# Hyena mixer: the value transposes moved behind the filter transform, and the spectrum products taken frequency block by frequency block

**Trace summary.** The page is one execution under the profiler, slowest core; times in us unless marked ns, Lnnn a source line. Parts: engine busy times, 40 slices in busy tenths (PEclk is TensorE's granted clock), DMA queues, the critical chain, the costliest instruction groups (busy, mean ns, idle before and its releaser), DMA issues.

```text
span 2220.3 us, 31627 instructions
## 1 busy us (share of the span) xinstructions
PE 2089.5 (94%) x13233; PEld 1641.6 (74%) x13233; DVE 1163.3 (52%) x1961; ACT 865.4 (39%) x1416; POOL 157.9 (7%) x225
## 2 busy tenths in 40 slices
PE   4999999999999989999999999997959999898998
PEld 2756567777777767766468878875947899788997
DVE  2332552655666566647164665755661645526454
ACT  2442334433333453231253333344632544515444
POOL 0000110102101100010010210111200000000000
PEclk8999999999999999999999999998579999999999
DMA  6335341545535546442153443444584555314553
GB/s 258 133 111 183 133 152 42 197 147 172 178 119 187 180 172 216 165 135 103 57 170 106 130 136 100 141 134 162 233 305 145 190 189 175 123 58 153 189 184 102
DMA packets 227243, 342.14 MB, mean 154 GB/s; under 512 B 9590, under 2 KB 190625, under 8 KB 224860
## 3 DMA queue, kind: packets, MB, share of 16 engines
q1 hardware_dynamic: 216064, 310.27, 40.8%
q0 software_dynamic: 10320, 29.58, 4.6%
q10 hardware_dynamic: 716, 0.26, 0.0%
HBM read 317.66 MB, written 24.51 MB: 154 GB/s over the span
## 4 chain that ended last, share of the span: by engine, by line
PE 87%; DVE 7%; ACT 2%; DMA 2%; issue 1%; SPq 0%; POOL 0%; ACTq 0%; DVEq 0%
PE bank L956 21%; PE bank L957 20%; PE bank L958 20%; PE bank L819 4%; PE bank L397 3%; PE bank L864 3%; PE bank L2475 2%; PE bank L1724 1%; PE bank L1351 1%; PE bank L637 1%; DMA arena<-mod_w 1%; PE bank L2057 1%; PE bank L627 1%; PE bank L495 1%; DVE arena L710 1%; DVE arena L721 1%
## 5 line engine op out<-in xcount | busy, mean ns | idle before, releaser
L956 PE MATMUL bank<-h_hi,w_hi 128*128 128x512 f32 (+1 forms) x1480 | 512.0, 346 | 11.8 <-DVE h_lo L725 11.2
L957 PE MATMUL bank<-h_lo,w_hi 128*128 128x512 f32 (+1 forms) x1480 | 504.4, 341 | 0.0
L958 PE MATMUL bank<-h_hi,w_lo 128*128 128x512 f32 (+1 forms) x1480 | 504.4, 341 | 0.0
L917 DVE TENSOR_TENSOR w_lo<-ring,w_hi 128x1024 fp32r<-128x1024 f32 (+1 forms) x282 | 323.8, 1185 | 284.6 <-ACT w_hi L910 284.5
L956 PEld LDWEIGHTS bank<-h_hi,w_hi 128*128 128x128 f32 x1480 | 283.0, 191 | 50.8 <-DVE h_lo L725 15.3
L910 ACT ACTIVATE w_hi<-ring 128x1024 fp32r<-128x1024 f32 (+1 forms) x282 | 274.0, 1019 | 102.0 <-PE bank L958 100.2
L958 PEld LDWEIGHTS bank<-h_hi,w_lo 128*128 128x128 f32 x1480 | 283.0, 191 | 32.0 <-issue 0.2
L957 PEld LDWEIGHTS bank<-h_lo,w_hi 128*128 128x128 f32 x1480 | 283.3, 191 | 29.2 <-issue 0.2
L956 PE MATMUL bank<-g_hi,w_hi 128*128 128x512 f32 (+1 forms) x704 | 241.1, 342 | 0.0
L957 PE MATMUL bank<-g_lo,w_hi 128*128 128x512 f32 (+1 forms) x704 | 236.9, 337 | 0.0
L958 PE MATMUL bank<-g_hi,w_lo 128*128 128x512 f32 (+1 forms) x704 | 236.7, 336 | 0.0
(11 more groups left out here) (328 smaller groups left out, 2959.7 us busy)
## 6 DMA issues: line engine op xcount, KB each, us to landing
ring<-ffn_w SPq DMA_DIRECT2D x120, 1024.0 KB, 5.1
mod_ring<-mod_w SPq DMA_DIRECT2D x88, 1024.0 KB, 6.8
ring<-ffn_w SPq DMA_DIRECT2D x16, 768.0 KB, 4.6
ring<-hy_w_in SPq DMA_DIRECT2D x12, 1024.0 KB, 5.3
arena<-mod_w SPq DMA_DIRECT2D x8, 1024.0 KB, 17.3
s_in_weights<-arena POOLq DMA_DIRECT2D x32, 256.0 KB, 3.3
s_out_weights<-arena POOLq DMA_DIRECT2D x16, 512.0 KB, 3.4
arena<-s_in_weights SPq DMA_DIRECT2D x8, 1024.0 KB, 10.9
```

The lines of the kernel that those rows point to most:

```text
L917: last = unit.tensor_tensor(self.lo[:, i % SPLIT, c:c + w], self.w.slot(i)[:, c:c + w], self.hi[:, i % SPLIT, c:c + w].bitcast(F32), ALU.s ...
L956: nc.tensor.matmul(o, w[0], v[0], start=first, stop=False)
L957: nc.tensor.matmul(o, w[0], v[1], start=False, stop=False)
L958: return nc.tensor.matmul(o, w[1], v[0], start=False, stop=last)
```

**Timings so far.**

- median of 3 runs: 2221.0 us (2220.44 to 2222.09)
- the profiled execution: 2222.09 us, span 2220.3 us
- mean granted TensorE clock: 0.965
- PE / PEld / DVE / ACT / POOL busy: 94% / 74% / 52% / 39% / 7%
- the chain that ended last: PE 87%, DVE 7%, ACT 2%, DMA 2%, issue 1%
- the stage from the taps to the output projection: 965 to 1058.6 us of the span

**Reference program.**

```python
def hyena_seq(h, w_in, b_in, conv_w, conv_b, filt, skip, w_out, b_out):
    n = h.shape[1]
    u = short_conv(h @ w_in + b_in, conv_w, conv_b)
    chunks = jnp.split(u, HYENA_ORDER + 1, axis=-1)
    gates, v = chunks[:-1], chunks[-1]
    kf = jnp.fft.rfft(hyena_kernel(n, *filt), n=2 * n, axis=0)
    for o, g in enumerate(reversed(gates[1:])):
        v = v * g
        vf = jnp.fft.rfft(v.astype(f32), n=2 * n, axis=1)
        y = jnp.fft.irfft(vf * kf[None, :, o, :], n=2 * n, axis=1)[:, :n]
        v = (y + v.astype(f32) * skip[o].astype(f32)).astype(h.dtype)
    return (v * gates[0]) @ w_out + b_out
```

**Modification.** The transposes of `v` go from ahead of the filter transform to behind it and behind the modulation place "mid 1", with ScalarE's copies to `vt`. The modulation places "mid 2" and "mid 3" go from behind the transforms of their sequence to ahead of them. The four units of a sequence are taken in the order frequency block, then channel half, instead of the reverse, and the inverse transform waits for all four products instead of two (first four channel blocks) and four.

```diff
--- before.py
+++ after.py
@@ -1666,53 +1666,51 @@
                                      start=True, stop=True).then_inc(self.t_summed, 1)
 
                 mods.tensor(pe, (self, "mid", 0))
-
+                pe.wait_ge(self.t_mixed, 2)
+                pe.wait_ge(self.loaded2, 32)
+                for n in range(8):
+                    part, fb, half = n // 4, n // 2 % 2, n % 2
+                    if n >= 4:
+                        pe.wait_ge(self.k_moved, n - 3)
+                    for t in range(2):
+                        last = nc.tensor.matmul(bank[n % 4][:, :], self.cs[:, part, t, fb * P:(fb + 1) * P],
+                                                self.sd[:, part, t, half * 512:(half + 1) * 512], start=(t == 0), stop=(t == 1))
+                    last.then_inc(self.k_summed, 1)
+
+                pe.wait_ge(self.t_folded, 2)
+                for c in range(KD):
+                    last = nc.tensor.matmul(bank[5][:, c:c + 1], self.absh[:, 0, c * P:(c + 1) * P], ones[:, 0:1], start=True, stop=True)
+                last.then_inc(self.t_norm, 1)
+
+                mods.tensor(pe, (self, "mid", 1))
                 pe.wait_ge(self.v_gated, KD)
                 for n in range(8):
                     t, half = divmod(n, 2)
                     if n < 4:
-                        pe.wait_ge(self.t_decayed, 5 + n)
+                        pe.wait_ge(self.k_moved, 5 + n)
                     else:
                         pe.wait_ge(self.v_moved, n - 3)
                     for q in range(4):
                         last = nc.tensor.transpose(bank[n % 4][:, q * P:(q + 1) * P], self.v[:, 4 * half + q, t * P:(t + 1) * P], ident[:, :])
                     last.then_inc(self.v_turned, 1)
-                pe.wait_ge(self.t_mixed, 2)
-                pe.wait_ge(self.loaded2, 32)
-                for n in range(8):
-                    part, fb, half = n // 4, n // 2 % 2, n % 2
-                    if n < 4:
-                        pe.wait_ge(self.v_moved, 5 + n)
-                    else:
-                        pe.wait_ge(self.k_moved, n - 3)
-                    for t in range(2):
-                        last = nc.tensor.matmul(bank[n % 4][:, :], self.cs[:, part, t, fb * P:(fb + 1) * P],
-                                                self.sd[:, part, t, half * 512:(half + 1) * 512], start=(t == 0), stop=(t == 1))
-                    last.then_inc(self.k_summed, 1)
-
-                pe.wait_ge(self.t_folded, 2)
-                for c in range(KD):
-                    last = nc.tensor.matmul(bank[5][:, c:c + 1], self.absh[:, 0, c * P:(c + 1) * P], ones[:, 0:1], start=True, stop=True)
-                last.then_inc(self.t_norm, 1)
-
-                mods.tensor(pe, (self, "mid", 1))
                 for s in range(self.SEQS):
+                    mods.tensor(pe, (self, "mid", 2 + s))
 
                     for n in range(4):
-                        half, fb = divmod(n, 2)
+                        fb, half = divmod(n, 2)
                         m = 4 * s + n
-                        if m < 2:
-                            pe.wait_ge(self.k_moved, 6 + 2 * m)
-                        else:
+                        if m == 0:
+                            pe.wait_ge(self.v_moved, 8)
+                        if m >= 2:
                             pe.wait_ge(self.s_prod, m - 1)
                         for part in range(2):
                             for t in range(2):
                                 last = nc.tensor.matmul(bank[2 * (m % 2) + part][:, :], self.cs[:, part, t, fb * P:(fb + 1) * P],
                                                         self.vt[:, 2 * s + t, half * 512:(half + 1) * 512], start=(t == 0), stop=(t == 1))
                         last.then_inc(self.s_summed, 1)
-                    mods.tensor(pe, (self, "mid", 2 + s))
+
                     for c in range(KD):
-                        pe.wait_ge(self.s_prod, 4 * s + (2 if c < KD // 2 else 4))
+                        pe.wait_ge(self.s_prod, 4 * s + 4)
                         m = KD * s + c
                         if m >= 2:
                             pe.wait_ge(self.y_scaled, m - 1)
@@ -1743,10 +1741,6 @@
                         if c > 1:
                             self.win.ahead(self.win.round, act, c // 2)
                         mods.scalar(act, (self, "in", c // 2))
-                for n in range(8):
-                    t, half = divmod(n, 2)
-                    act.wait_ge(self.v_turned, n + 1)
-                    nc.scalar.activation(self.vt[:, t, half * 512:(half + 1) * 512], bank[n % 4][:, :], ACT.Copy).then_inc(self.v_moved, 1)
                 act.wait_ge(self.t_masked, 1)
                 nc.scalar.activation(self.absh.rearrange("p a b -> p (a b)"), self.hfb.rearrange("p a b c -> p (a b c)"), ACT.Abs).then_inc(self.t_abs, 1)
                 for n in range(8):
@@ -1755,6 +1749,10 @@
                     nc.scalar.activation(self.kf[:, 2 * part + fb, half * 512:(half + 1) * 512], bank[n % 4][:, :], ACT.Copy).then_inc(self.k_moved, 1)
                 mods.scalar(act, (self, "mid", 0))
                 mods.scalar(act, (self, "mid", 1))
+                for n in range(8):
+                    t, half = divmod(n, 2)
+                    act.wait_ge(self.v_turned, n + 1)
+                    nc.scalar.activation(self.vt[:, t, half * 512:(half + 1) * 512], bank[n % 4][:, :], ACT.Copy).then_inc(self.v_moved, 1)
                 act.wait_ge(self.t_inv, 1)
                 preload(ACT.Sqrt)
                 for m in range(2 * KD):
@@ -1826,8 +1824,9 @@
                 mods.vector(dve, (self, "mid", 1))
                 dve.wait_ge(self.k_moved, 8)
                 for s in range(self.SEQS):
+                    mods.vector(dve, (self, "mid", 2 + s))
                     for n in range(4):
-                        half, fb = divmod(n, 2)
+                        fb, half = divmod(n, 2)
                         m = 4 * s + n
                         cols = slice(half * 512, (half + 1) * 512)
                         vr, vi = bank[2 * (m % 2)][:, :], bank[2 * (m % 2) + 1][:, :]
@@ -1846,7 +1845,6 @@
                         nc.vector.tensor_tensor(self.prod[:, fb, cols], self.tmp[:, 0, :], self.tmp[:, 1, :], ALU.add).then_inc(self.s_step, 1)
                         dve.wait_ge(self.s_step, 5 * m + 5)
                         nc.vector.tensor_tensor(self.prod[:, 2 + fb, cols], self.tmp[:, 2, :], self.tmp[:, 3, :], ALU.subtract).then_inc(self.s_prod, 1)
-                    mods.vector(dve, (self, "mid", 2 + s))
                     for c in range(KD):
                         m = KD * s + c
                         v = self.v[:, c, s * LAT:(s + 1) * LAT]
```

More of the change, by code:

```diff
@@ L1668, in tensor @@
                 mods.tensor(pe, (self, "mid", 0))
-                pe.wait_ge(self.v_gated, KD)
-                for n in range(8):
-                    t, half = divmod(n, 2)
-                    if n < 4:
-                        pe.wait_ge(self.t_decayed, 5 + n)
-                    else:
[L1676 to L1679, removed]
                 pe.wait_ge(self.t_mixed, 2)
@@ L1698, in tensor @@
                 mods.tensor(pe, (self, "mid", 1))
+                pe.wait_ge(self.v_gated, KD)
+                for n in range(8):
+                    t, half = divmod(n, 2)
+                    if n < 4:
+                        pe.wait_ge(self.k_moved, 5 + n)
+                    else:
+                        pe.wait_ge(self.v_moved, n - 3)
+                    for q in range(4):
+                        last = nc.tensor.transpose(bank[n % 4][:, q * P:(q + 1) * P], self.v[:, 4 * half + q, t * P:(t + 1) * P], ident[:, :])
+                    last.then_inc(self.v_turned, 1)
                 for s in range(self.SEQS):
+                    mods.tensor(pe, (self, "mid", 2 + s))
                     for n in range(4):
-                        half, fb = divmod(n, 2)
+                        fb, half = divmod(n, 2)
                         m = 4 * s + n
-                        if m < 2:
-                            pe.wait_ge(self.k_moved, 6 + 2 * m)
-                        else:
+                        if m == 0:
+                            pe.wait_ge(self.v_moved, 8)
+                        if m >= 2:
                             pe.wait_ge(self.s_prod, m - 1)
```

**Estimate beforehand.** The prediction took TensorE to bound the Hyena stage, its filter products waiting for VectorE's mixing of the taps. It summed 9.8 + 4.3 + 3.4 = 17.5 us to 2238.5 us, between 2232 and 2246, with slower at 0.94.

**Outcome.** New time over old: 1.0107, so slower.

The changed kernel takes 2246.08 us (median; 2243.32 to 2246.7) beside 2221.55 us before: 24.5 us more, a ratio of 1.0107 with a 95% interval of 1.009 to 1.0126. The forecast of 2238.5 us had the sign and most of the size; the time lies 0.1 us above 2246, the upper end of its range.

What follows compares the result with a forecast made beforehand.

Steps and rivals of the forecast that it cites:

- The transposes have no benefit behind the filter transform: Ahead of the filter products: moving them gains nothing, leaves TensorE idle about 4.5 us, puts 3.71 us back on the path.
- Sequence 0: Modulation matmuls' end to first inverse matmul: 27.0 instead of 17.2 us with transposes, panels and all four products, +9.8 us.
- Sequence 1: Same stretch in the next sequence: modulation no longer hides a product, 21.0 instead of 16.7 us, +4.3 us.
- Nothing behind absorbs it: Stages behind: if later panel or weight waits absorbed most of 14 us, about 2224 us; within 0.2% given 0.04.
- the clock term: Dense matmuls behind three new TensorE idle stretches over 4 us: lower granted clock costs 3.4 us, none to 7 possible.

**Why the prediction was right, and where it was too small.**

The main cause of the 24.5 us (2221.55 to 2246.08) is the wait of the inverse transform for all four products of a sequence, at a place where TensorE has nothing left to run beneath VectorE's last product, and the fall of TensorE's clock in that wait. With the old unit order put back alone in the changed kernel, the time was 2230.86 us, 8.0 us above before, and the stage was 13.5 us shorter than in the changed kernel: two waits of 4.12 us were gone, and the inverse transforms took 13.98 us instead of 16.82 and 16.62. The 9.5 us of the stage that were still lost then are the transposes (3.71), the filter transform at the lower clock (16.86 instead of 14.00) and the waits for panels (1.59 and 1.41).

Point by point, by the trace of the changed kernel:

- The transposes have no benefit behind the filter transform and open a wait ahead of it. Right: the filter transform waited 4.43 us for VectorE's mixing of the taps (4.5 were forecast), and its start behind the taps was the same, 13.7 us after their first matmul in both kernels.
- Sequence 0: 9.8 us were forecast, from transposes (3.71), two modulation panels that are not there yet (a wait of 1.9) and a wait for the last product. Measured: from the end of the second modulation place to the inverse transform 27.6 us instead of the 27.0 forecast and the 17.3 of before. The wait for panels was 2.4 us (1.00 and 1.37).
- Sequence 1: forecast +4.3, measured 21.1 instead of 16.8 us, +4.3.
- Nothing behind absorbs it. Nearly right: the stage is 23.0 us longer, the span 22.6; behind the stage 1.1 us come back.
- The step that failed is the size of the clock term: 3.4 us for three waits, with none to 7 called possible. It equals two falls at 1.7 us, a price taken from one stretch of 4 us in the kernel before that ran at a granted clock of 0.57. All three waits lowered the clock: it went from 1.00 to 0.50 within waits of 4.1 to 4.4 us and came back only 5 to 6 us into the dense matmuls. The filter transform took 16.92 us and the inverse transforms 16.82 and 16.62, instead of 14.0, together 8.3 us more, above the 7 called possible. The 4.9 us between 3.4 and 8.3 are nearly all of the 5.1 us by which the sum of 17.5 falls short of the 22.6 in the span.
- The price of 1.7 us was too low already in the trace of the kernel before, as these 4 us left out the first 1.6 us of the slow matmuls. The dense matmuls began at 1726.40, behind a wait, started 0.21 us apart until 1731.3 and 0.12 us apart afterwards:

```profile
1726.40 0.58 PE L956 MATMUL bank<-h_hi,w_hi 128*128 128x256 f32 x1 [2.11 <-DVE h_lo L725]
...
1731.05 0.41 PE L956 MATMUL bank<-h_hi,w_hi 128*128 128x256 f32 x1
1731.26 0.35 PE L957 MATMUL bank<-h_lo,w_hi 128*128 128x256 f32 x1
...
1731.92 0.28 PE L956 MATMUL bank<-h_hi,w_hi 128*128 128x256 f32 x1
1732.04 0.28 PE L957 MATMUL bank<-h_lo,w_hi 128*128 128x256 f32 x1
```

The 23 matmuls of these 5.05 us would take 2.7 at the later pace, so this fall cost an estimated 2.3 us; three of them make 6.9 instead of the 3.4 of the forecast.

That it is the clock was shown by filling the three waits with matmuls of constants: the granted clock was 1.00 behind them, all three transforms took 14.0 us again, and the time was 2238.70 us, 15.8 us above before. The stage got back 5.0 us of the 8.3, as the clock then fell in the waits for the panels; the rest of the difference in time lies outside the stage, where traced executions differ by a few microseconds.

On the general form: the Trainium skill, in "TensorE: Matmul & The Clock Gate", section "HAM oscillation — how this bites in real kernels", describes bursts of matmuls with waits between them that start at the lower clock each time. The trace agrees: the granted clock was 0.50 in the first microseconds of each of the three transforms.

The parts are not independent. In the kernel before, the new order alone cost 8.9 us and the modulation moved ahead alone 9.7 us. The order alone left waits of 2.04 and 2.26 us, since the modulation matmuls still ran beneath the product; both moves together made each 4.12 us. Moving the transposes back ahead of the filter transform in the changed kernel recovered only 2.2 us of the time, 3.0 us of the stage: the filter transform took 14.00 us again, but the wait for panels grew from 2.4 to 4.8 us in their place, and the clock fell in it. The transposes moved alone in the kernel before were not tried.

**What to carry to other kernels.**

Small matmuls placed between two dependent steps are cover: before they are moved, look up what ends the wait that they stand in, and whether their own operands are there earlier. A loosely chosen order of units is a dependency: when the inverse transform needed all four products instead of two, it waited 4.12 us for the last one with nothing else to run, and 2.04 and 2.26 us with the modulation's matmuls there. For a TensorE wait of over 4 us ahead of dense matmuls add, beside the wait, the loss at the lower clock: 2.6 to 2.9 us each in the changed kernel, 1.5 and 1.8 behind two such waits when the transposes were put back. And read the price of a fall from the whole slow stretch, from its first dense matmul to the return of the pace.

**What the runs showed of the hardware.**

The clock can also fall in shorter waits, and not each time. Waits of 2.04 and 2.26 us behind about 2 us of modulation matmuls were followed by inverse transforms of 14.08 us in one case and of 15.69 to 15.77 us in three, over two kernels; behind the first of these waits in the kernel before with the new order alone, the granted clock was 0.53 to 0.62 for 4 us. Two waits for panels behind each other, of 1.00 and 1.37 us in the changed kernel, left it at 1.00, and so did 1.59 and 1.41 us in the changed kernel with the old unit order. But 1.16 and 1.41 us in the changed kernel with its long waits filled lowered it to 0.50. So the length of the wait alone does not tell whether the clock falls; what does was not tried. Nor is the loss per fall fixed: behind the same waits of 4.12 us the inverse transforms took 16.82 and 16.62 us in the changed kernel, but 15.50 and 15.77 us in the same kernel with the transposes put back ahead of the filter transform. Each of these is from one traced execution. Single executions of such kernels differ by a few microseconds: the kernel before with the new order alone ranged from 2228.49 to 2233.56 us. Only one of its executions has a trace, so it is not shown that the clock makes up this spread.
